# A diffusion backbone layer on eight cores: the FFN gate's modulation computed during the FFN, and state steps spread over 64 slots

### What does this kernel compute?

```python
def modulation(cvec, w_ada, b_ada):
    return jax.nn.silu(cvec) @ w_ada + b_ada          # (2048) @ (2048, 12288)

def trunk_layer(x, mod, h0_f, h0_b, p):
    shift_m, scale_m, gate_m, shift_f, scale_f, gate_f = jnp.split(mod, N_MOD, axis=-1)
    h = rmsnorm(x, p["g_pre_mix"]) * (1.0 + scale_m) + shift_m
    proj = h @ p["w_in"]
    u_a, v_a, u_b = jnp.split(proj, [D_CHUNK, 2 * D_CHUNK], axis=-1)
    y_a = chunk_mlp_mixer(u_a, v_a, ...)
    y_b, hf, hb = s5_mixer(u_b, ...)                  # scan over 1,024 positions, GLU behind it
    mix = jnp.concatenate([rmsnorm(y_a, ...), rmsnorm(y_b, ...)], axis=-1) @ p["w_out"]
    x = x + gate_m * rmsnorm(mix, p["g_post_mix"])
    h = rmsnorm(x, p["g_pre_ffn"]) * (1.0 + scale_f) + shift_f
    f = jnp.square(jax.nn.relu(h @ p["w_ff1"])) @ p["w_ff2"]
    x = x + gate_f * rmsnorm(f, p["g_post_ffn"])
    return x, hf, hb
```

### What was edited?

1. Modulation pieces 80 to 95 (the FFN's gate) leave the main section. They become eight pieces of [128, 4096], twice the size, sent through the FFN's weight buffers ahead of groups 3 to 10, with 32 matmuls each; ScalarE copies each result out of a bank of PSUM, VectorE adds the bias and forms the gate, and a transpose at group 12 makes the rows, which are stored and loaded back.
2. The other 48 pieces fall on three of every four main slots.
3. State steps no longer trail by 8 slots: slots 8 to 31 hold 32 steps (one or two each), slots 32 to 63 one each. `u_b` is projected from slots 0, 6, 12, 18, 24, 32, 40 and 48. No slots follow the 64th.
4. The largest packet of the weight transfers goes from 8192 to 4096 bytes.

```diff
-    SLOTS = 64 + LAG
+    SLOTS = 64
+    def steps(t):
+        if t < LAG:
+            return []
+        return list(range((t - LAG) * 4 // 3, (t - LAG + 1) * 4 // 3)) if t < 32 else [t]
+    UB_AT = (0, 6, 12, 18, 24, 32, 40, 48)
...
-    PACKET = 8192
+    PACKET = 4096
+    def mod_of(t):
+        return 3 * (t // 4) + t % 4
...
+    GATE_AT, ROWS_AT = 3, 12
     ff1_pieces(0)
     for G in range(NG):
+        if 0 <= G + 1 - GATE_AT < 8:
+            fsrc.append((("gate", G + 1 - GATE_AT, 0), w_gate[G + 1 - GATE_AT]))
         if G + 1 < NG:
             ff1_pieces(G + 1)
         ff2_pieces(G)
...
@@ pe_main
-            if s >= 0:
+            for s in steps(t):
                 states(s)
                 if s % 2 == 0 and s >= 4:
                     out((s - 4) // 2)
-            if t < 64:
-                mod(t)
+            if t % 4 < 3:
+                mod(mod_of(t))
...
@@ act_main
+            for s in steps(t - 1):
+                if s + 2 < 64:
+                    decay(s + 2)
+            for s in steps(t):
+                if s >= 4 and s % 2 == 0:
+                    gelu((s - 4) // 2)
...
-            if 0 <= s and s + 2 < 64:
-                decay(s + 2)
...
@@ pe_ff1
+        if 0 <= G - GATE_AT < 8:
+            q = G - GATE_AT
+            wv = ff_ready(e, ("gate", q, 0))
+            e.wait_ge(ac.sem, ac["relu", G - 1, 6])
+            for c in range(2):
+                for k in range(16):
+                    mm = e.matmul(PS[(G * 8 + 2) % 4][:, 2 * c:2 * c + 2], lhsT=wv[:, k, c * 128:(c + 1) * 128], rhs=SCT[:, k, :],
+                                  start=(k == 0), stop=(k == 15))
+            done.inc(mm, ("gate", q))
...
+            if i == 2 and 0 <= G - GATE_AT < 8:
+                e.wait_ge(ac.sem, ac["gate", G - GATE_AT])
```

More of the change, by code:

```diff
@@ L66, in build @@
     vec_d = din("vec", [128, 192])
-    w_ada = din("w_ada", [96, 128, 2048])
+    w_ada = din("w_ada", [80, 128, 2048])
+    w_gate = din("w_gate", [8, 128, 4096])
     w_in_c = din("w_in_c", [16, 128, 2048])
@@ L183, in build @@
     ACCB = [carve(A_TAIL, 512) for _ in range(4)]
-    NST, GROW, GCOL = SIGT[0][:, 0:256], SIGT[0][0:64, 256:384], SIGT[0][:, 384:448]
+    NST = SIGT[0][:, 0:256]
+    GROW, GCOL = [SIGT[0][0:32, 256:384], TFC[0:32, 0:128]], [SIGT[0][:, 384:416], TFC[:, 128:160]]
     NSB = ACCB[2]
@@ L207, in build @@
     LAG = 8
-    SLOTS = 64 + LAG
-    def ub_of(t):
-        gt, i = divmod(t - LAG + 8, 8)
-        return (gt, i) if 0 <= gt < 8 and i < 4 else None
-    PACKET = 8192
+    SLOTS = 64
[4 more added lines that the diff above has]
+    UB_AT = (0, 6, 12, 18, 24, 32, 40, 48)
+    def ub_of(t):
+        for gt, t0 in enumerate(UB_AT):
+            if t0 <= t < t0 + 4:
+                return gt, t - t0
+        return None
+    PACKET = 4096
+    def mod_of(t):
+        return 3 * (t // 4) + t % 4
     def flat(tile):
@@ L228, in build @@
             wanted.append((("u", (t - 32) // 4), t, t + 3))
-        if t < 64:
-            wanted.append((("ada", 32 + t), t, t))
+        if t % 4 < 3:
+            wanted.append((("ada", 32 + mod_of(t)), t, t))
     free_at = [-2, -2, -2, -2, 16]
@@ L963, in sp_main @@
         for t in range(LAG, SLOTS):
[L964 to L975, removed]
+            for s in steps(t):
+                gt, i = divmod(s, 8)
+                if i == 4 and gt < 7:
+                    shuffle(gt + 1)
+                if i == 6 and gt < 7:
+                    toeplitz(gt + 1)
+                if s % 2 == 0 and 2 <= s and s // 2 + 2 < 32:
+                    rec1(s // 2 + 2)
+                if s % 2 == 1 and 7 <= s and (s - 7) // 2 + 3 < 32:
+                    rec2((s - 7) // 2 + 3)
+                if s % 2 == 1 and s >= 5:
+                    store_y((s - 5) // 2)
             if t == 20:
@@ L983, in sp_main @@
                 head_load((t - 25) // 4)
[L984 to L990, removed]
+        e.wait_ge(pe_.sem, pe_["U", 31])
+        for k in range(2):
+            sy = C("st_y2_%d" % k, 16)
+            e.wait_ge(sy.sem, sy[24 + k])
+        for u, q in ((0, 0), (0, 1), (0, 2)):
+            yg_load(e, u, q)
         for P in (30, 31):
             store_y(P)
+        for q in range(3):
+            yg_load(e, 1, q)
     def pool_main(e):
@@ L996, in pool_main @@
         for t in range(LAG, SLOTS):
-            s = t - LAG
             pool_pieces(e, t, t + 1)
[L999 to L1006, removed]
+            for s in steps(t):
+                if s % 2 == 0:
+                    P = s // 2
+                    e.wait_ge(dv.sem, dv["scan", s])
+                    if P >= 2:
+                        e.wait_ge(pe_.sem, pe_["y", P - 2])
+                    for w in range(2):
+                        done.inc(e.tensor_tensor(out=q_view(s, w), in0=s_view(s), in1=tab(s, w, 0), op=ALU.mult), ("q", s))
+            if t >= 32:
                 pool_u(e, t - 32)
[L1008 to L1011, removed]
+        e.wait_ge(pe_.sem, pe_["ada", 79])
+        C("ld_wg", 16).inc(e.dma_start(out=flat(WG), in_=w_glu, max_dma_last_dim=PACKET), "wg")
+        pool_acc(e, 31)
     def pool_u(e, r):
@@ L1117, in out, with mod @@
             done.inc(mm, ("y", P))
-        def mod(t):
-            if t % 4 == 0:
-                if t:
+        def mod(m):
+            if m % 4 == 0:
+                if m:
                     ac = C("m_act")
-                    e.wait_ge(ac.sem, ac["ada", t - 1])
+                    e.wait_ge(ac.sem, ac["ada", m - 1])
                 else:
@@ L1127, in mod @@
                 e.matmul(PS[3][:, 0:8].rearrange("p (k v) -> p k v", v=2), lhsT=IDF,
-                         rhs=BADA[:, 32 + t:36 + t].unsqueeze(2).to_broadcast([128, 4, 2]), start=True, stop=False)
-            done.inc(ada_matmuls(e, 32 + t, PS[3][:, 0:8]), ("ada", 32 + t))
+                         rhs=BADA[:, 32 + m:36 + m].unsqueeze(2).to_broadcast([128, 4, 2]), start=True, stop=False)
+            done.inc(ada_matmuls(e, 32 + m, PS[3][:, 0:8]), ("ada", 32 + m))
         ht, bt = C("s_act"), C("s_act")
@@ L1134, in pe_main @@
         for t in range(SLOTS):
-            s = t - LAG
-            if s == 0:
+            if t == LAG:
                 gen_done(e)
@@ L1141, in pe_main @@
                 v(t)
-            elif t < 64:
+            else:
                 uu(t - 32)
-            if s >= 0:
+            for s in steps(t):
                 states(s)
@@ L1206, in gelu, with mod @@
                                       func=AF.Gelu_apprx_tanh), ("y", P, g2))
[L1208 to L1211, removed]
+        def mod(m):
+            e.wait_ge(pe_.sem, pe_["ada", 32 + m])
+            done.inc(e.activation(out=MODT[:, 29 + m:33 + m, :], in_=PS[3][:, 0:8].rearrange("p (k v) -> p k v", v=2), func=AF.Copy),
+                     ("ada", m))
         for t in range(SLOTS):
-            s = t - LAG
-            if s == 0:
+            if t == LAG:
                 gen_done(e)
@@ L1223, in act_main @@
                 v(t)
-            elif t < 64:
+            else:
                 uu(t - 32)
[L1226 to L1229, removed]
+            for s in steps(t - 1):
+                if s + 2 < 64:
+                    decay(s + 2)
+            for s in steps(t):
+                if s >= 4 and s % 2 == 0:
+                    gelu((s - 4) // 2)
+            if t % 4 < 3 and mod_of(t) % 4 == 3:
+                mod(mod_of(t))
             if t < 3:
@@ L1234, in act_main @@
                 done.inc(e.activation(out=smcol(48, 16), in_=smcol(32, 16), func=AF.Sqrt, bias=EPSC, scale=1.0 / 1024.0), "rootv")
-            if 33 <= t < 65:
+            if t >= 33:
                 ya(t - 33)
-            if 0 <= s and s + 2 < 64:
-                decay(s + 2)
+        ya(31)
         for P in (30, 31):
@@ L1325, in dve_main @@
                 wst(1)
-            if 32 <= t < 64:
+            if t >= 32:
                 z(t - 32)
@@ L1329, in dve_main @@
                     wst((t - 32) // 2 + 2)
-            step(t - LAG)
+            for s in steps(t):
+                step(s)
         q(63)
@@ L1346, in sp_glu @@
                 e.wait_ge(dv.sem, dv["grow"])
-                C("st_rows", 16).inc(e.dma_start(out=rows_d.rearrange("w v (k q) -> (w v k) q", q=128), in_=GROW), "rows")
+                C("st_rows", 16).inc(e.dma_start(out=rows_d[0].rearrange("v (k q) -> (v k) q", q=128), in_=GROW[0]), "rows")
                 e.wait_ge(po.sem, po["ns"])
@@ L1401, in pe_glu @@
         e.wait_ge(dv.sem, dv["gcol"])
-        done.inc(e.transpose(out=PS[1][0:64, 0:128], in_=GCOL, identity=IDF), "grow")
+        done.inc(e.transpose(out=PS[1][0:32, 0:128], in_=GCOL[0], identity=IDF), "grow")
         wg = C("ld_wg", 16)
@@ L1497, in dve_glu @@
         done, ac, pe_ = C("glu_dve"), C("glu_act"), C("glu_pe")
[L1498 to L1501, removed]
+        done.inc(e.tensor_tensor(out=GCOL[0].rearrange("p (v k) -> p v k", v=2), in0=MODT[:, 32:48, :].rearrange("p k v -> p v k"),
```

(48 more changed lines are left out.)

### What does the profiler show before the change?

How to read it: one execution, slowest core, us unless ns; L and a number is a source line. 1 busy time by engine, 2 the same in 40 slices (tenths; PEclk the granted TensorE clock), 3 DMA queues, 4 the chain that set the end, 5 groups by cost and what they waited for, 6 DMA issues and landing times.

```text
span 3119.1 us, 44021 instructions; the slowest of 8 cores (3082.5 to 3119.1 us)
## 1 busy us (share of the span) xinstructions
PE 2698.9 (87%) x14643; PEld 1306.1 (42%) x14899; DVE 1724.5 (55%) x2561; ACT 754.0 (24%) x1377; POOL 656.7 (21%) x569
## 2 busy tenths in 40 slices
PE   1516979988766899999999999999689999999996
PEld 1316534444332444444444444444234444444442
DVE  6865345777758666424454544546424454545547
ACT  1237323433335444330001000012220001000013
POOL 3725312365533222100000000000410000000004
PEclk9998989999878899999999999999889999999998
DMA  9986788877673533544444444445753444444435
GB/s 226 210 207 179 143 166 174 177 160 163 132 203 67 170 129 122 149 72 78 82 70 80 80 70 81 77 72 95 201 148 71 81 77 73 82 74 75 81 68 189
DMA packets 135112, 378.48 MB, mean 121 GB/s; under 512 B 20768, under 2 KB 60512, under 8 KB 122992
## 3 DMA queue, kind: packets, MB, share of 16 engines
q0 software_dynamic: 54640, 207.63, 38.8%
q1 hardware_dynamic: 80256, 168.02, 16.7%
HBM read 508.18 MB, written 75.04 MB: 187 GB/s over the span
## 4 chain that ended last, share of the span: by engine, by line
PE 70%; DVE 10%; DMA 9%; issue 4%; POOL 4%; ACT 2%; SPq 1%; DVEq 0%; ACTq 0%; POOLq 0%
PE PS L1769 27%; PE PS L1794 25%; PE PS L1716 3%; PE PS L1049 3%; PE PS L1060 3%; DMA SB<-w_ada 2%; PE PS L1068 2%; PE PS L584 2%; DMA ys<-SB 1%; POOL SB L1681 1%; POOL SB L1698 1%; DMA SB<-ub 1%; DMA xpos<-SB 1%; DMA SB<-ys 1%; DVE SB L2005 1%
## 5 line engine op out<-in xcount | busy, mean ns | idle before, releaser
L1769 PE MATMUL PS<-SB 128*128 128x512 bf16 x4014 | 884.6, 379 | 5.4 <-ACT SB L1917 1.1
L1794 PE MATMUL PS<-SB 128*128 128x512 bf16 x3762 | 839.2, 382 | 43.1 <-ACT SB L1889 37.3
L2005 DVE TENSOR_TENSOR SB<-PS,SB 128x512 f32<-128x512 f32 x928 | 636.1, 691 | 149.7 <-DVE SB L2005 114.2
L1991 DVE TENSOR_TENSOR SB<-SB 128x512 bf16<-128x512 f32 x256 | 187.1, 732 | 789.6 <-ACT SB L1917 789.6
L1769 PEld LDWEIGHTS PS<-SB 128*128 128x128 bf16 x4096 | 400.7, 98 | 484.1 <-issue 1.5
L1794 PEld LDWEIGHTS PS<-SB 128*128 128x128 bf16 x3840 | 377.0, 98 | 500.6 <-issue 53.5
L1917 ACT ACTIVATE SB<-PS 128x512 f32<-128x512 f32 x256 | 152.5, 597 | 1462.1 <-PE PS L1769 1462.1
L1590 POOL DMA_DIRECT2D SB<-w_ff x128 | 91.5, 715 | 1596.0 <-PE PS L1769 793.5
L1716 PE MATMUL PS<-SB 128*128 128x512 bf16 x1001 | 224.2, 382 | 9.7 <-ACT SB L1492 7.4
L444 PE MATMUL PS<-SB 128*128 128x2 bf16 x1536 | 53.4, 164 | 128.1 <-DMA SB<-w_ada 128.1
L1716 PEld LDWEIGHTS PS<-SB 128*128 128x128 bf16 x1024 | 100.9, 99 | 128.9 <-issue 13.4
(11 more groups left out here) (197 smaller groups left out, 2477.1 us busy)
## 6 DMA issues: line engine op xcount, KB each, us to landing
SB<-w_ff POOLq DMA_DIRECT2D x128, 1024.0 KB, 8.4
SB<-w_ada POOLq DMA_DIRECT2D x96, 512.0 KB, 10.9
SB<-xp SPq DMA_DIRECT2D x16, 1024.0 KB, 6.3
ys<-SB SPq DMA_DIRECT2D x16, 1024.0 KB, 6.1
yp<-SB SPq DMA_DIRECT2D x15, 1024.0 KB, 4.5
SB<-rec SPq DMA_DIRECT2D x32, 386.0 KB, 5.9
rec<-SB SPq DMA_DIRECT2D x16, 516.0 KB, 3.9
SB<-xs SPq DMA_DIRECT2D x8, 1024.0 KB, 38.6
```

The costliest lines, as they stand in the source:

```text
L1769: mm = e.matmul(PS[(G * 8 + i) % 4][:, :], lhsT=wv[:, k, (cc % 2) * 128:(cc % 2 + 1) * 128], rhs=HTU[u][k][:, th * 512:(th + 1) * 512], st ...
L1794: mm = e.matmul(PS[4 + n % 4][:, :], lhsT=AT[G % 2][:, cc, t * 128:(t + 1) * 128], rhs=wv[:, cc, (nb % 2) * 512:(nb % 2 + 1) * 512], start ...
L1991: done.inc(e.tensor_tensor(out=AT[G % 2][:, cc, th * 512:(th + 1) * 512], in0=R, in1=R, op=ALU.mult), ("sq", G, i))
L2005: done.inc(e.tensor_tensor(out=fsl, in0=PS[bank][:, :], in1=fsl, op=ALU.add), ("f", G, n))
```

### What were the times without the change?

| | before |
|---|---|
| time, median of 3 runs | 3128.75 us (3123.34 to 3135.53) |
| the profiled execution: its own time, span of the slowest core | 3120.74 us, 3119.1 us |
| PE busy / DVE busy over the span | 87% / 55% |
| granted TensorE clock, die 0 / die 1 | 0.961 / 0.964 |
| chain that ended last: PE, DVE, DMA | 70%, 10%, 9% |
| queue q0 (weights): packets, MB, share of 16 engines | 54640, 207.63 MB, 38.8% |
| `w_ff` piece, median from issue to landing | 8.4 us |
| `w_ada` piece, median from issue to landing | 10.9 us |

### What happened to the run time?

Change in run time: -0.65%.

| | before | after |
|---|---|---|
| time, median (range) | 3126.78 us (3120.61 to 3388.0), 20 runs | 3104.98 us (3100.14 to 3540.21), 20 runs |
| the profiled execution, span of its slowest core | 3119.1 us | 3102.9 us |
| ratio of the times, 95% interval | | 0.9935 (0.992 to 0.9951) |

The kernel got 21.8 us faster by the medians (0.70%), and 0.65% by the ratio.

What follows compares the result with a forecast made beforehand. TensorE was taken to bound the main section to 830 us, then state steps alone for 50 us. Terms -34 + 8 - 9 + 11 - 8 = -32 us, 3 us kept back for smaller packets, gave 3100 us, range 3078 to 3122.

Steps and rivals of the forecast that it cites:

- 34 of the 50 us: Tail behind the last full slot: with the steps spread and a few us of lag, some 16 us remain, gaining 34 us.
- its second term: Main slots: a quarter fewer pieces take away half of TensorE's 18.7 us of waits for w_ada, 8 us.
- this stretch bound by TensorE: Behind 567 us, up to 830 us: TensorE is the bound, busy 234.20 of 263 us.
- The moved steps' share of TensorE: In the slots: TensorE's part of the eight moved state steps costs about 1 us a step at full clock, 8 us.
- 9 us of TensorE's work for the moved pieces and 2 us of waits: FFN: the gate pieces return as 9 us and perhaps 2 us of waits; no stall expected from three buffers.
- 3 us were held back: Whole kernel: 3 us of the summed gain kept back for the smaller packets.
- The forecast's strongest case against itself: Start, 410 to 830 us: half-size packets cost transfers; doubled steps stall TensorE; together 45 us, ending at 3142 us.

### Why the prediction came out as it did

The forecast was 3100 us (3078 to 3122) from 3128.75; measured were 3104.98 against 3126.78 us, a gain of 21.8 us where 29 were forecast. The time lay in the range and the direction was right; several terms were not, and partly offset each other.

**The main cause: no slots with state steps alone.** The forecast let 34 of the 50 us go, in which only the last eight state steps ran. In the kernel before, 50 us passed after the last full slot in which VectorE worked through eight state steps and TensorE was busy 16.62 us. From the last `u_a` matmul to the section's last activation took 54.8 us before and 19.8 us after (median of the cores). With the steps spread over the other slots and nothing else changed it took 19.3 us, and the kernel's last VectorE instruction came 17.0 us sooner, as much as with the whole change (17.3 us). The term was forecast as 34 us and measured 35.0.

**Missed: the barrier behind the tail takes 9 us back.** The forecast took everything behind the last activation as unchanged. Before, the barrier opened 6.0 us behind it; now 14.9 us, and 15.3 us with the steps spread alone. The long tail had hidden two things. The load of `w_glu` (the GLU's weights, issued by GpSimd) used to go out 35 us ahead of the last activation; now it goes out 4 us ahead, and GpSimd's drain at the barrier ends 2.3 us after that load has landed, on all eight cores. SyncE, which opened the barrier before, now has its eight stores (11.5 us on one core) and three loads to issue at the end, and is ready only 2.2 us ahead of GpSimd. With the load issued 5.6 us sooner and SyncE's three loads moved behind the barrier, it opened 3.7 us sooner behind the last activation, and 1.7 us sooner behind the last `u_a` matmul.

**The gate's pieces leave the main section: near in the sum, wrong in its second term.** Forecast were 9 us of TensorE's work and 8 us of waits for `w_ada`, 17 us. With this part alone the slots shrank by 16.7 + 4.3 = 21.0 us. The waits for `w_ada` did go, but they were worth next to nothing: they stood in slots 32 to 63 (7.4 to 18.9 us before, none with the gate moved alone), and this stretch shrank by 4.3 us, which is what its eight pieces took. On core 5 TensorE waited there for VectorE (13.0 us) and ScalarE (10.9 and 10.3 us) in place of `w_ada` (14.3 us). What gained instead was a wait that the forecast didn't have: before, TensorE stood 4.2 to 16.4 us (median 15.3) at the first state step for the reordered `u_b`, a small transfer; with the gate moved alone the median was 3.6 us. That this made up for the missing 8 us was luck.

**Wrong in slots 32 to 63: TensorE's work was taken as the pace.** The forecast called this stretch bound by TensorE, busy 234 of 263 us, and the change took from it four `u_b` tiles (3.45 us each) and eight pieces (0.55 us each), 18 us in all (a tile is 16 matmuls, estimated at the 27.57 us that 128 of them take in the FFN), yet it shortened by 2.7 us. In the changed kernel VectorE sets the pace there: it is busy 227 of 253 us, and with two of its additions left out of each step the stretch fell from 251.2 to 218.6 us.

Before the change VectorE was busy only 198 of 263 us, with the same 32 state steps. Its time rose as TensorE's work fell. Most of the rise is in two additions of each step. Groups of VectorE, 580 to 810 us, core 1, before (busy, mean ns; idle before), then after:

```profile
L1303 DVE SCALAR_TENSOR_TENSOR SB<-PS,SB 128x512 f32<-128x512 f32 x28 | 20.7, 739 | 50.8 <-PE PS L1076 50.8
L1279 DVE TENSOR_TENSOR SB<-SB 128x256 f32<-128x256 f32 x27 | 20.5, 758 | 0.0
L1278 DVE TENSOR_TENSOR SB<-SB 128x256 f32<-128x256 f32 x27 | 18.3, 678 | 0.0
```

```profile
L1299 DVE TENSOR_TENSOR SB<-SB 128x256 f32<-128x256 f32 x28 | 37.4, 1334 | 0.0
L1298 DVE TENSOR_TENSOR SB<-SB 128x256 f32<-128x256 f32 x28 | 26.1, 934 | 0.0
L1323 DVE SCALAR_TENSOR_TENSOR SB<-PS,SB 128x512 f32<-128x512 f32 x28 | 20.4, 730 | 16.5 <-PE PS L1095 16.5
```

VectorE waits 34 us less for TensorE, and its two additions take 2.27 in place of 1.44 us a step (medians of the cores: 2.19 and 1.44 us), 24 us over 32 steps. So this part of its busy time is waiting in another form. The timelines of VectorE and then GpSimd in the changed kernel, core 0:

```profile
795.58 1.50 DVE L1298 TENSOR_TENSOR SB<-SB 128x256 f32<-128x256 f32 x1
797.00 3.30 DVE L1299 TENSOR_TENSOR SB<-SB 128x256 f32<-128x256 f32 x1
```

```profile
795.52 1.27 POOL L1046 TENSOR_TENSOR SB<-SB 128x512 f32<-128x512 f32 x1
796.73 0.76 POOL L449 DMA_DIRECT2D SB<-w_ada  x1
797.51 1.28 POOL L1037 TENSOR_TENSOR SB<-SB 128x512 f32<-128x512 f32 x1
798.74 1.26 POOL L1046 TENSOR_TENSOR SB<-SB 128x512 f32<-128x512 f32 x1
```

Two additions of the same shape take 1.50 and 3.30 us and each ends 0.3 us behind an addition of GpSimd (L1046). Where GpSimd is idle, as from 440 to 443 us, the same ones take 0.41 us:

```profile
440.61 0.41 DVE L1298 TENSOR_TENSOR SB<-SB 128x256 f32<-128x256 f32 x1
```

The Trainium skill says under "SBUF — State Buffer", section "SBUF: two separate sides", that a VectorE operation with two SBUF inputs and a GpSimd operation that reads SBUF exclude each other for their whole length. This trace agrees. Why the two meet more often after the change no run here shows.

**Moved work in slots 0 to 31, right only in the sum.** The moved steps' share of TensorE was put at 8 us. With the steps spread alone these slots grew by 12.0 us (four `u_b` tiles of 3.45 us among it), though the wait for the reordered `u_b` was gone there on all cores, and slots 32 to 63 didn't shrink in return. With the gate gone as well, the stretch was 0.7 us shorter than before: the waits that went paid for the moved work.

**The FFN: right.** Forecast 9 us of TensorE's work for the moved pieces and 2 us of waits; measured 10.0 us longer to the end (7.7 us with the gate moved alone). TensorE's timeline there (core 2 after the change) shows no wait for a piece:

```profile
1415.21 27.79 PE L1837 MATMUL PS<-SB 128*128 128x512 bf16 x126
1442.84 0.94 PE L1790 MATMUL PS<-SB 128*128 128x2 bf16 x32
1443.86 27.57 PE L1812 MATMUL PS<-SB 128*128 128x512 bf16 x125
```

**Smaller packets: not seen.** 3 us were held back for them. The forecast's strongest case against itself was that they cost transfer time. Alone they gave a ratio of 0.9989 (0.9962 to 1.0016), and undoing them in the changed kernel moved the first v matmul by 0.3 us.

**Open.** The two parts alone ended 17.0 and 8.0 us sooner, 25 us together, both together with the old packets 14.2 us. Of the 11 us missing, some 3 stand ahead of the first v matmul, which came 4 to 8 us later in all kernels with both parts and under 1 us later with either alone; undoing the packets moved it by 0.3 us, and no run here found the cause. About 5 more stand in slots 0 to 31: the wait for the reordered `u_b` goes with either part (median 15.3 us before, none with the steps spread, 3.6 us with the gate moved), so it can be gained only once. About 5 more stand in the FFN; one profiled execution of each kernel can't settle these.

### What carries over to other kernels?

A tail that is removed uncovers what it hid: list what each engine still has to issue or to have landed at the barrier behind it, and expect part of the gain to turn into that wait. Work and waits taken from the busiest engine shorten a stretch only as far as the others can follow, and another engine's busy time isn't fixed: here 18 us of TensorE's work were worth 2.7 us, while two of VectorE's additions, beside a busy GpSimd, came to take 24 us more. A wait that ends is worth something only if no other wait takes its place: the 14 us for `w_ada` were worth next to nothing, the 12 us less at one small urgent transfer nearly all of their length.

### What did the runs show of the hardware?

- GpSimd's drain ended 2.2 to 2.3 us after the landing of the weight load that GpSimd had issued itself, on all eight cores after the change and with the load moved (3.1 to 3.3 us with the steps spread alone, 4.0 to 4.1 us in the changed kernel with packets of 8192 bytes): a load issued close ahead of a drain puts its landing on the barrier. The drain has a length of its own too: where the load had landed before it began, it took 8.8 us in the kernel before, 10.5 us with the gate moved alone and 3.7 us with small packets alone.
- Halving the packets of the weight queue, alone, took it from 54,640 to 105,328 packets for the same 207.63 MB, and its share of the 16 engines from 38.8% to 41.5%; in the changed kernel the shares were 39.4% and 41.3%. The gate moved alone, with large packets, stood at 41.0%, so the packets are not all of it.
- VectorE's 128x256 addition took 0.41 us beside an idle GpSimd and 3.30 us beside a busy one.
